# Sparse attention behind two other mixers: all values of a block of queries in one group, compressed scores made a pair ahead, longer lags

## The edit

- Values: the group of a block of queries (both branches, both heads, and the compressed values) is issued at once, 14 steps behind its first scores, in place of three groups at lags 9 and 11. For the compressed values `VC` gets a plane for each block of queries, zero outside its 32 rows, so that these matmuls read 128 rows and not 32.
- Compressed scores of a pair are made 6 steps before it begins (in step 2 for the first pair), and VectorE's work on them is spread over steps.
- Lags: weighing 4 to 6, transposing 6 to 9; `SS` has 10 buffers and not 8, `PT` 6 and not 8.
- Queries: eighths of query tiles 3 to 7 fall into odd steps; half of tile 1 is multiplied in steps 0 to 3 and tile 2 in steps 6 to 13.

```diff
-    for m in (8, 0, 1):
+    for m in (8, 0):
         p.tile("nsa_t", m)
-    for m in range(2, 8):
+    for m in range(1, 8):
...
-            VC = sb("VC", [128, 4, 64], stack=ar)
+            VC = sb("VC", [128, 4, 4, 64], stack=ar)
...
-            SS = [sb(f"SS{i}", [128, S], stack=ar) for i in range(6)] + SQ
-            PT = [sb(f"PT{i}", [128, S], stack=ar) for i in range(7)] + [ACC]
+            SS = [sb(f"SS{i}", [128, S], stack=ar) for i in range(8)] + SQ
+            PT = [sb(f"PT{i}", [128, S], stack=ar) for i in range(5)] + [ACC]
...
-        SCALE, TURN, FIRST, SECOND = 4, 6, 9, 11
-        LAST = N + SECOND
+        SCALE, TURN, VALUES = 6, 9, 14
+        LAST = N + VALUES
         def out_at(f):
-            return max(PAIR * f + PAIR + SECOND - 4, GROUP * (f // 2) + GROUP) + 1
+            return max(PAIR * f + PAIR + VALUES - 4, GROUP * (f // 2) + GROUP) + 1
+        def small_at(f):
+            return PAIR * f - 6 if f else 2
+        def query_after(s):
+            return {4: 1, 15: 2}.get(s, s // PAIR + 1 if 2 * PAIR <= s <= 6 * PAIR and s % PAIR == 0 else None)
+        def queries_before(s):
+            return {4: 2}.get(s, s // PAIR + 2 if PAIR <= s < 6 * PAIR and s % PAIR == 0 else None)
+        def queries_in(s):
+            if s < 4:
+                return 1, s + 4
+            if 6 <= s < 14:
+                return 2, s - 6
+            return (s // PAIR + 2, s % PAIR // 2) if PAIR <= s < 6 * PAIR and s % 2 else None
...
-            tile("nsa_t", 1, A)
+            for kk in range(4):
+                part("nsa_t", 1, kk, A)
...
-                    e.wait_ge(*kv_a.at(("q", 2 * f + hh)))
-                    e.wait_ge(*kv_v.at(("q", 2 * f + hh)))
+                    if f > 0:
+                        e.wait_ge(*kv_a.at(("q", 2 * f + hh)))
+                        e.wait_ge(*kv_v.at(("q", 2 * f + hh)))
...
+                if s < 2:
+                    e.wait_ge(*kv_a.at(("q", s)))
+                    e.wait_ge(*kv_v.at(("q", s)))
...
-            def values(u, br):
+            def values(u):
                 f, i, _, _ = STEPS[4 * u]
-                c = 64 * (f // 2) + 256 * br
-                if br == 0 and i == ORDER[0]:
+                if i == ORDER[0]:
                     enter(4 + f % 2, ("pair", f))
+                    e.wait_ge(*free_a.at(("small turn", f)))
                 if u == 0:
                     e.wait_ge(*free_a.at(("kv_v", 0, 3)))
-                e.wait_ge(*free_a.at(("turn", 4 * u + 2 * br + 1)))
-                for j in range(i + 1):
-                    for hh in range(2):
-                        t = e.matmul(BANK[4 + f % 2][64 * hh:64 * hh + 64, ROWS[i]], VS[:, j, c:c + 64],
-                                     PT[(4 * u + 2 * br + hh) % NPT][:, ROWS[j]], start=br == 0 and j == 0, stop=False)
-                t.then_inc(matmul.did(("values", u, br)))
-            def small_values(u):
-                f, i, _, _ = STEPS[4 * u]
-                if u == 0:
                     e.wait_ge(*free_v.at(("cmp", 1)))
-                e.wait_ge(*free_a.at(("small turn", f)))
-                rows = slice(32 * i, 32 * i + 32)
+                e.wait_ge(*free_a.at(("turn", 4 * u + 3)))
+                out = [BANK[4 + f % 2][64 * hh:64 * hh + 64, ROWS[i]] for hh in range(2)]
+                for br in range(2):
+                    c = 64 * (f // 2) + 256 * br
+                    for j in range(i + 1):
+                        for hh in range(2):
+                            e.matmul(out[hh], VS[:, j, c:c + 64], PT[(4 * u + 2 * br + hh) % NPT][:, ROWS[j]],
+                                     start=br == 0 and j == 0, stop=False)
                 for hh in range(2):
-                    t = e.matmul(BANK[4 + f % 2][64 * hh:64 * hh + 64, ROWS[i]], VC[rows, f // 2, :],
-                                 PC[f % 2][rows, 128 * hh:128 * hh + 128], start=False, stop=True)
-                t.then_inc(matmul.did(("mix", u)))
+                    t = e.matmul(out[hh], VC[:, i, f // 2, :], PC[f % 2][:, ROWS[hh]], start=False, stop=True)
+                t.then_inc(matmul.did(("values", u)))
             for s in range(LAST):
-                if s < N and s % PAIR == 0:
-                    small_scores(s // PAIR)
                 if TURN <= s < N + TURN:
-                    if (s - TURN) % PAIR == 0:
-                        small_turn((s - TURN) // PAIR)
                     turn(s - TURN)
                 if s < N:
                     scores(s)
-                if s >= FIRST and (s - FIRST) % 4 == 0 and s < N + FIRST:
-                    values((s - FIRST) // 4, 0)
-                if s >= SECOND and (s - SECOND) % 4 == 0:
-                    values((s - SECOND) // 4, 1)
-                    small_values((s - SECOND) // 4)
-                if s < 3 * GROUP and s % 2 == 0:
-                    part("nsa_t", 2 + s // PAIR, s % PAIR // 2, A)
+                for f in range(8):
+                    if s == small_at(f):
+                        small_scores(f)
+                    if s == small_at(f) + 7:
+                        small_turn(f)
+                if s >= VALUES and (s - VALUES) % 4 == 0:
+                    values((s - VALUES) // 4)
+                if queries_in(s):
+                    part("nsa_t", *queries_in(s), A)
...
-            query_high(1)
-            for s in range(LAST + 2):
+            for s in range(LAST + 3):
...
-                    f, n = v // PAIR, 128 * (STEPS[v][1] + 1)
-                    if v % PAIR == 0:
-                        e.wait_ge(*matmul.at(("small turn", f)))
-                        if f > 1:
-                            e.wait_ge(*matmul.at(("mix", 4 * f - 5)))
-                        e.activation(PC[f % 2], BANK[score_bank["small turn", f]][:, 0:256], ACT.Copy).then_inc(
-                            free_a.did(("small turn", f)))
+                    n = 128 * (STEPS[v][1] + 1)
                     e.wait_ge(*matmul.at(("turn", v)))
                     if v >= NPT:
-                        e.wait_ge(*matmul.at(("values", (v - NPT) // 4, (v - NPT) % 4 // 2)))
+                        e.wait_ge(*matmul.at(("values", (v - NPT) // 4)))
                     e.activation(PT[v % NPT][:, 0:n], BANK[score_bank["turn", v]][:, 0:n], ACT.Copy).then_inc(
                         free_a.did(("turn", v)))
                 if s < N:
...
                         e.wait_ge(*weighed.at(("over", u - 4)))
                     e.activation(scores, scores, ACT.Exp, bias=NM[:, s % 8:s % 8 + 1], scale=-1.0,
                                  accum_out=SM[:, u % 4, 2 * hh + br:2 * hh + br + 1]).then_inc(exped.did(s))
-                    if s % PAIR == 0:
-                        e.wait_ge(*weighed.at(("shifted", s // PAIR)))
-                        e.activation(CD8, CD8, ACT.Exp, scale=-1.0).then_inc(exped.did(("small", s // PAIR)))
-                    if s < 3 * GROUP and s % PAIR == 0:
-                        before("nsa_t", 2 + s // PAIR)
-                    if s < 3 * GROUP and s % PAIR == PAIR - 1:
-                        query_high(2 + s // PAIR)
+                if query_after(s):
+                    query_high(query_after(s))
+                if queries_before(s):
+                    before("nsa_t", queries_before(s))
                 for f in range(8):
+                    if s == small_at(f) + 2:
+                        e.wait_ge(*weighed.at(("shifted", f)))
+                        e.activation(CD8, CD8, ACT.Exp, scale=-1.0).then_inc(exped.did(("small", f)))
+                    if s == small_at(f) + 7:
+                        e.wait_ge(*matmul.at(("small turn", f)))
+                        if f > 1:
+                            e.wait_ge(*matmul.at(("values", 4 * f - 5)))
+                        e.activation(PC[f % 2], BANK[score_bank["small turn", f]][:, 0:256], ACT.Copy).then_inc(
+                            free_a.did(("small turn", f)))
                     if s == out_at(f):
-                        e.wait_ge(*matmul.at(("mix", 4 * f + 3)))
+                        e.wait_ge(*matmul.at(("values", 4 * f + 3)))
                         e.wait_ge(*matmul.at(("att", GROUP * (f // 2) + GROUP - 1)))
                         e.activation(KHH[:, slot(f), :], BANK[4 + f % 2][:, :], ACT.Copy).then_inc(
...
-            e.memset(VC[:, :, :], 0.0).then_inc(set_v.did("vc"))
+            e.memset(VC[:, :, :, :], 0.0).then_inc(set_v.did("vc"))
...
-                e.tensor_copy(VC[32 * i:32 * i + 31, :, :],
+                e.tensor_copy(VC[32 * i:32 * i + 31, i, :, :],
...
+            def small_shifted(f):
...
+            def small_weighed(f):
...
-            for s in range(LAST + 2):
-                if s < N and s % PAIR == 0:
-                    small_scores(s // PAIR)
+            for s in range(LAST + 3):
                 if s < N:
                     biased_scores(s)
-                if s % 4 == 0 and SCALE <= s < N + SCALE:
-                    weights_of((s - SCALE) // 4)
                 if SCALE <= s < N + SCALE:
```

(30 more changed lines are left out.)

## The computation

```python
qblk = lax.dynamic_slice_in_dim(q, start, Q, 1).astype(jnp.float32) * scale
...
s = jnp.einsum('bqgrd,bngd->bgrqn', qblk, kc32)          # 31 compressed keys
s = s + bias_tab[t5_bucket(dist_c)].reshape(Q, n_cmp, G, R).transpose(2, 3, 0, 1)
p_c = masked_softmax(s, dist_c >= 0)
o_c = jnp.einsum('bgrqn,bngd->bqgrd', p_c, vc32)
...
s = jnp.einsum('bqgrd,bgqnld->bgrqnl', qblk, k_sel)      # selected keys
...
p_s = masked_softmax(s, mask_s).reshape(B, G, R, Q, n_top, SEL_LEN)
o_s = jnp.einsum('bgrqnl,bgqnld->bqgrd', p_s, v_sel)
...
s = jnp.einsum('bqgrd,bkgd->bgrqk', qblk, kwin)          # keys of the window
...
p_w = masked_softmax(s, mask_w)
o_w = jnp.einsum('bgrqk,bkgd->bqgrd', p_w, vwin)
o = gg[..., 0:1] * o_c + gg[..., 1:2] * o_s + gg[..., 2:3] * o_w
```

## The kernel as it stood

| | us |
|---|---|
| time, median of 3 | 2200.48 |
| the profiled execution, its own time | 2193.51 |
| its span | 2191.7 |
| TensorE (PE) busy | 2106.5 (96%) |
| VectorE (DVE) busy | 1036.3 (47%) |
| ScalarE (ACT) busy | 825.9 (38%) |
| weight load (PEld) busy | 1711.9 (78%) |
| mean granted TensorE clock | 0.975 of full speed |

### Its profile

How to read it: one execution, slowest core, us unless ns; L and a number is a source line. 1 busy time by engine, 2 the same in 40 slices (tenths; PEclk the granted TensorE clock), 3 DMA queues, 4 the chain that set the end, 5 groups by cost and what they waited for, 6 DMA issues and landing times.

```text
span 2191.7 us, 25456 instructions
## 1 busy us (share of the span) xinstructions
PE 2106.5 (96%) x10172; PEld 1711.9 (78%) x10172; DVE 1036.3 (47%) x1705; ACT 825.9 (38%) x1290; POOL 12.7 (1%) x24
## 2 busy tenths in 40 slices
PE   7899999999999999999999999999999999999997
PEld 6678788888887787787888888777777777888886
DVE  5635444443354254243544432475776636444323
ACT  4563333323323333333433322334666634333221
POOL 0000000000000000000000000000000000000000
PEclk9999999999999999999999999999898999999998
DMA  3212222233322222122232323332110022222231
GB/s 133 75 60 68 97 96 96 97 92 98 115 84 66 72 96 77 66 94 87 79 100 98 100 89 96 118 117 95 39 40 20 1 87 71 97 98 100 89 96 65
DMA packets 51812, 184.38 MB, mean 84 GB/s; under 512 B 5818, under 2 KB 6090, under 8 KB 51440
## 3 DMA queue, kind: packets, MB, share of 16 engines
q1 hardware_dynamic: 49248, 171.99, 24.0%
q0 software_dynamic: 2160, 10.63, 1.4%
q10 hardware_dynamic: 288, 0.15, 0.0%
HBM read 180.61 MB, written 2.14 MB: 83 GB/s over the span
## 4 chain that ended last, share of the span: by engine, by line
PE 88%; DVE 6%; ACT 4%; issue 2%; DMA 0%; SPq 0%; DVEq 0%; ACTq 0%
PE bank L393 69%; PE bank L442 6%; PE bank L796 2%; PE bank L810 2%; PE bank L680 1%; DVE WL L1302 1%; ACT WH L865 1%; PE bank L781 1%; PE bank L782 1%; PE bank L670 1%; PE bank L493 1%; PE bank L459 1%; PE bank L821 1%; PE bank L576 0%; DVE XT L1640 0%
## 5 line engine op out<-in xcount | busy, mean ns | idle before, releaser
L1302 DVE TENSOR_TENSOR WL<-RAW,WH 128x1024 fp32r<-128x1024 f32 (+1 forms) x326 | 391.4, 1205 | 584.5 <-ACT WH L865 583.8
L393 PE MATMUL bank<-AH,WH 128*128 128x512 f32 x1584 | 628.0, 400 | 22.8 <-ACT AH L875 15.8
L393 PE MATMUL bank<-AL,WH 128*128 128x512 f32 x1584 | 622.4, 396 | 3.8 <-DVE AL L1320 3.8
L393 PE MATMUL bank<-AH,WL 128*128 128x512 f32 x1584 | 619.8, 395 | 1.9 <-DVE WL L1302 1.9
L865 ACT ACTIVATE WH<-RAW 128x1024 fp32r<-128x1024 f32 (+1 forms) x326 | 338.0, 1041 | 584.0 <-PE bank L393 503.8
L393 PEld LDWEIGHTS bank<-AH,WH 128*128 128x128 f32 x1584 | 302.6, 191 | 90.1 <-issue 20.4
L393 PEld LDWEIGHTS bank<-AL,WH 128*128 128x128 f32 x1584 | 302.0, 191 | 70.6 <-DVE AL L1320 10.0
L393 PEld LDWEIGHTS bank<-AH,WL 128*128 128x128 f32 x1584 | 302.2, 191 | 66.9 <-DVE WL L1302 2.8
L393 PE MATMUL bank<-HH,WL 128*128 128x512 f32 x528 | 205.4, 389 | 0.0
L393 PE MATMUL bank<-HH,WH 128*128 128x512 f32 x528 | 205.4, 389 | 0.0
L393 PE MATMUL bank<-HLO,WH 128*128 128x512 f32 x528 | 205.4, 389 | 0.0
(11 more groups left out here) (300 smaller groups left out, 2266.8 us busy)
## 6 DMA issues: line engine op xcount, KB each, us to landing
RAW<-in_ffn_in SPq DMA_DIRECT2D x132, 512.0 KB, 3.5
RAW<-in_ffn_out SPq DMA_DIRECT2D x48, 512.0 KB, 3.5
RAW<-in_ret_t SPq DMA_DIRECT2D x32, 512.0 KB, 3.5
RAW<-in_ffn_out SPq DMA_DIRECT2D x24, 384.0 KB, 3.1
RAW<-in_w_in_t SPq DMA_DIRECT2D x17, 512.0 KB, 3.6
RAW<-in_ret_v SPq DMA_DIRECT2D x16, 512.0 KB, 3.6
RAW<-in_ret_out SPq DMA_DIRECT2D x16, 512.0 KB, 3.7
RAW<-in_nsa_t SPq DMA_DIRECT2D x9, 512.0 KB, 3.5
```

The source lines that it names most:

```text
L393: t = e.matmul(BANK[b][:, :], wt[:, sl], xx[:, slot(kk) if name == "nsa_out" else kk, :], start=kk == 0 and n == 0, stop=kk == kt - 1 and ...
L1302: e.tensor_tensor(WL[w][:, 0:n], RAW[r][:, 0:n], WH[w][:, 0:n], ALU.subtract).then_inc(w_low.did(v))
```

## Forecast, written ahead of the run

The prediction took TensorE to bound the 227 us of attention steps. Its terms, 10 + 2 + 4 + 4 - 2 = 18 us of gain, gave 2182 us, with a range of 2167 to 2196.

## Timing with the edit

Change in run time: -1.3%.

The changed kernel takes 2168.72 us (median of 4 runs, 2165.94 to 2173.35), the kernel before 2198.47 us in the same comparison (4 runs, 2194.83 to 2201.64). The ratio is 0.9867 with a 95% interval of 0.9842 to 0.9892: 29 us faster where 18 were forecast. The time lies 2 us above the lower end of the range.

The account below looks back on a forecast made before the run.

Parts of the forecast that it names:

- Waits for weighing: Attention steps: 13.0 us in 16 places where a transpose waits for VectorE's weighing of scores; 10 us expected to go.
- The other waits of 4.1 us: Attention steps: scores waiting for VectorE at the start and elsewhere cost TensorE 4.1 us; 2 us expected to go.
- no earlier wait takes its place: Attention steps: with longer lags there are enough buffers that removed transpose waits do not reappear earlier; no size of its own.
- The clock: Attention steps: the clock falls to 0.83 where TensorE idles 2 to 3 us; fewer gaps give some 4 us back.
- Fewer groups of values: Values matmuls: one group per block instead of three removes 64 starts; half of 64 times 0.14 us, 4 us saved.
- The 2 us set against the gain: Larger clearing of compressed values, longer last values group after the last transpose, longer pipeline fill: together 2 us lost.
- The feared other side: Values bursts keep scores from VectorE, fill and drain idle, all 16 waits return, clock stays lower: about 2208 us; slower 0.04.

## Afterwards

### Why the direction was right and the gain larger than forecast

**The main cause.** In the attention steps TensorE kept being held up by VectorE, and the longer lags with their buffers are the largest part of the gain, shown both ways: with them alone the kernel before went from 2194.4 to 2179.5 us (ratio 0.9933, 0.9911 to 0.9954), and with short lags put back into the changed kernel it took 2185.6 us in place of 2168.7 (ratio 0.9951 in place of 0.9867, 17 us by the medians, 18 by the ratios). In the trace the waits of transposes for the weighing, 13.0 us in 16 places, are gone in both kernels with long lags. The second cause is that the compressed scores of a pair no longer fall on its first step, where a query tile and a weight split fall as well: put back there, the kernel took 7 us more by the medians and 10 by the ratios (0.9911). The two, with the remaining shifts in the schedule, take the ratio to 0.9872 with the values still in two groups; the single group of values adds nothing that can be measured (0.9867; the intervals reach 0.0025 to 0.0029 to either side, 6 us).

**In what form the gain came.** Each timed execution has its span and the mean clock that TensorE was granted. The span times the clock is, as an estimate, the time that full clock would have taken, and the rest of the span is lost to the clock. Between the 24 executions of the kernel before the span varies by 12.8 us, and it follows the loss to the clock, which varies by 13.5 us; the part at full clock varies by 6.3 us. (The clock is recorded to 0.001, which is 2 us of a span.) Means in us:

| kernel | executions | at full clock | lost to the clock |
|---|---|---|---|
| before | 24 | 2135.8 | 57.9 |
| changed | 4 | 2124.5 | 42.8 |
| before, with longer lags alone | 4 | 2135.1 | 43.6 |
| before, with the single group of values alone | 10 | 2139.7 | 46.8 |
| changed, with short lags | 8 | 2133.2 | 50.2 |
| changed, with the compressed scores put back | 4 | 2127.3 | 47.3 |
| changed, with the values in two groups | 4 | 2129.6 | 37.9 |
| changed, with compressed values over 32 rows | 4 | 2126.7 | 42.9 |

Of the gain of 26 us in these means, 15 us are clock and 11 us are shorter work and less idle time. What the longer lags brought by themselves is nearly all clock.

**Waits for weighing: 10 of 13.0 us were to go.** Right in kind and too low: all went. The reason given, that two steps between weighing and transpose are too few where VectorE has a pair's extra work, is what the run with short lags shows: 24.0 us of such waits, up to 2.84 us near the start of a pair, behind a query tile (0.68 and 1.40 us) and a weight split (1.23 us).

**The other waits of 4.1 us, of which 2 us were to go, and "no earlier wait takes its place".** This step failed: the 4.1 us became 4.9 us. The count of buffers for weighed scores was right, but the two banks for fresh scores were not thought of. With long lags alone TensorE waited 12.0 us in 11 places for VectorE to add the bias and free a bank, where it had been 2.7 us. Longer lags give no slack in front of that operation. The moved work and the single group brought it down: in the changed kernel 4.9 us of that wait are left, 3.2 us of them in the fill of the pipeline, and it is 6.7 us with the compressed scores put back and 8.1 us with the values in two groups. The wait for the bank of the query tiles, 2.4 us, is new. TensorE's idle time in the stage fell by 5.6 us only, not by 12.

**The compressed scores had no term of their own.** The forecast counted their move as part of the 12 us of waits. Put back, they cost 7 to 10 us in time: 4.8 us more idle time in the stage of the profiled execution, and a mean clock of 0.978 in place of 0.980.

**The clock: 4 us were forecast.** This is the term that was mis-sized most: 15 us, by the table. The two profiled executions show about half of it, 34.2 us at half clock in the stage before and 20.5 us after, of which half is 6.8 us, since the one of the changed kernel is its slowest. The Trainium skill, page "TensorE: Matmul & The Clock Gate", section "Terms", prices time at a lowered clock as that time multiplied by one minus the share of pulses passed. The spread of the 24 executions agrees with that form, and at the trace's lower level, 0.50, the price is the half taken above. The sign was right. The reason, that fewer gaps give a higher clock, does not hold in every run: with the single group of values alone TensorE idled for 28.0 us of the stage and not for 17.9, and its mean clock over 10 executions was 0.979 against 0.974 before. The kernel before has a counterexample of its own: two windows of 20 us with 2.2 and 2.8 us of idle time had a clock of 0.83, and this one, with 2.4 us, had 1.00:

```profile
1600.00:1620.00 20.00, 17.62 (x150) 13.95 (x151) 14.97 (x52) 12.99 (x38) 0.00 (x0) 1.00 0.10 26
```

**Fewer groups of values: 4 us were forecast.** Here the forecast credited a saving of TensorE's work as time. The work did shrink, from 214.2 - 17.1 = 197.1 us of busy time at full clock in the stage to 198.1 - 10.3 = 187.8 us. With the values in two groups in the changed kernel, 32 of the 64 saved starts, the part at full clock is 5.1 us longer and the loss to the clock 4.9 us smaller: no time is gained. With the single group alone in the kernel before, the waits for weighing grew from 13.0 to 24.1 us, the part at full clock grew by 4 us, and the 7 us that were gained are clock. The price of a start was also read too high: 0.20 us was set against 0.06 us, the mean pace in a group, but the matmuls of a group start in pairs, and pair follows pair at 0.10 us. The part that comes from the number of rows is 0.10 us in each of 32 groups, 3 us: with 32 rows put back the 0.20 us came back in all 32, the part at full clock rose by 2.2 us and the median by 3 us, which its interval does not separate from nothing. The Trainium skill, page "TensorEngine Tiling (Array Packing)", section "Key Properties", says that a change of tiling mode drains TensorE; the 0.20 us at the change from 128 by 64 to 32 by 64, against 0.10 us without one, agree.

**The 2 us set against the gain** are not seen as such. The fill still has the longest wait of the changed kernel, 3.2 us before the scores of an early step of 512 keys. It was not tried by itself.

**The feared other side**, that bursts of values keep scores from VectorE so that the waits return elsewhere, came true in part: waits of 11.3 us of other kinds stand where 17.1 us stood. They did not outweigh the rest, and the clock rose instead of staying low.

**What was luck.** The mechanism, waits for weighing that longer lags remove, was right. That the time still lies inside the range, 2 us from its end, owes something to errors of opposite sign: idle time was credited with 12 us and gave 5.6, the clock was credited with 4 us and gave 15.

**What stays open.** From the kernel with long lags alone (0.9933) to the one with all but the single group (0.9872) there are 13 us by the ratios and 10 by the medians. Of them 10 and 7 are the compressed scores by the run that put these back, and 2 to 3 us the compressed values over 128 rows. The rest, query matmuls in odd steps, half a query tile moved into the first steps, and the order of work within a step, was not taken apart. Lags and numbers of buffers were changed together. Nor was the clock separated from the waits: no run changed one and not the other, so that the longer lags raised the clock is shown, and by which of their effects is not.

### What to carry to other kernels

In a pipeline over in-order engines, read each wait at the place where one engine has extra work once per round: either the lag behind that engine must cover the extra work, or the work must be moved, and a longer lag only helps the waits behind it, not the buffers ahead of it. Before crediting a cheaper matmul sequence, ask whether TensorE waits in that stage: with short lags the saving came back as waits, and with long ones as a lower clock. Do both, longer lags and moved periodic work (compressed scores, weight splits, query tiles): lags alone gained 15 us, the moved work and the single group with short lags 9 us, all together 26 to 29 us. And compare the clock over all executions: one pair of profiled executions showed about half of what it gave.

### What the hardware showed that was not expected

A TensorE with more work ran at a higher clock and ended at the same time. The changed kernel and the one with its values in two groups have a stage of 210.4 us each; the first spent 20.5 us of it at half clock, the second 10.2 us, and over four runs each the mean clock of the whole kernel was 0.980 (0.978 to 0.982) and between 0.982 and 0.983 (0.981 to 0.985). The four overlap at their edges, and why the clock differs was not isolated.

Nor does the idle time just ahead of a fall tell whether it comes. Two falls of the changed kernel, each with a window ahead of it:

```profile
1690.00:1695.40 5.40, 5.25 (x48) 4.51 (x48) 3.96 (x20) 4.09 (x15) 0.00 (x0) 1.00 0.01 3
1695.40:1698.80 3.40, 3.40 (x24) 2.97 (x21) 1.26 (x5) 0.76 (x3) 0.00 (x0) 0.50 0.00 0
1700.60:1705.60 5.00, 3.87 (x36) 2.95 (x30) 4.58 (x21) 4.47 (x14) 0.00 (x0) 1.00 0.01 3
1705.60:1709.10 3.50, 3.50 (x35) 3.50 (x36) 0.97 (x5) 1.35 (x7) 0.00 (x0) 0.51 0.02 5
```

TensorE had idled for 0.15 of 5.4 us ahead of the first and for 1.13 of 5.0 us ahead of the second. In the kernel with two groups of values it idled for 0.85 of 5.4 us in the same place, and no fall followed:

```profile
1690.00:1695.40 5.40, 4.55 (x38) 3.21 (x39) 4.79 (x20) 4.91 (x17) 0.00 (x0) 1.00 0.00 0
1700.60:1705.60 5.00, 5.00 (x51) 3.96 (x50) 4.55 (x17) 3.34 (x10) 0.00 (x0) 1.00 0.00 0
```
